# Choosing the first experts one head at a time in a two-layer hybrid block, and copying the keys out of PSUM by ScalarE

## The chip, the cores and the metric

The kernel runs on one core of a Trainium2 chip. The metric is the device time of one execution in microseconds (us). It computes two layers of a backbone over 256 context tokens and 256 latent tokens; all data are float32.

## What is computed

Each layer mixes tokens (a long convolution, an RWKV recurrence and windowed attention, joined by an output projection) and then applies PEER, a feed-forward part that looks up experts. The change touches PEER alone. For a tile of 128 tokens the reference does this:

```python
def chunk(xc):
    q = (xc @ wq).reshape(PEER_CHUNK, PEER_HEADS, 2, PEER_DQ // 2)
    s1 = jnp.einsum('chd,hnd->chn', q[:, :, 0], k1).astype(jnp.float32)
    s2 = jnp.einsum('chd,hnd->chn', q[:, :, 1], k2).astype(jnp.float32)
    v1, i1 = lax.top_k(s1, PEER_TOPK)
    v2, i2 = lax.top_k(s2, PEER_TOPK)
    cand = (v1[..., :, None] + v2[..., None, :]).reshape(...)
    cidx = (i1[..., :, None] * PEER_NKEYS + i2[..., None, :]).reshape(...)
    sc, pos = lax.top_k(cand, PEER_TOPK)
    eidx = jnp.take_along_axis(cidx, pos, axis=-1)
    gate = jax.nn.softmax(sc, axis=-1)
    act = jax.nn.gelu(jnp.einsum('cd,chkd->chk', xc, u[eidx]), approximate=False)
    return jnp.einsum('chk,chkd->cd', (gate * act).astype(xc.dtype), v[eidx])
```

There are 8 heads, 128 keys in each half of a head, 16 experts per head, so 128 experts per token. Each expert is a row of 1024 floats in `u` and one in `v`. Layer 0 runs PEER for context and latent tokens (4 tiles of 128), layer 1 for the latent tokens alone (2 tiles): 6 tiles, 128 rows of each table for each.

## The kernel before

**Phases.** The program is a row of phases; in each, every engine runs an instruction list written out by `Phase.run`. A stage (`Select` is one) is a generator of steps on each engine. Between its steps, steps of the expert rows are laid: one slot of `ExpertRows` holds one `u` row and, 24 slots later (`LAG`), one `v` row. `rows` is the number of slots laid among the steps behind the first `after`, `lead` the number laid among the first `after`. No slot of a phase can be reached by an engine before the steps ahead of it in its list.

**Three choices.** `choose` runs three times: for the context tiles (starting near 357 us of the trace), for the latent tiles of layer 0 (near 1190 us), and for the latent tiles of layer 1 (near 2443 us). In the first and the third no rows run yet, as their experts are not known: they take `FIRST = dict(select=87, after=8, lead=0)`, so that 8 steps of `Select` come first and 87 slots are laid among the other 29 steps, three behind each. The second takes `lead=12`, as rows of the context tiles are still under way.

**Select.** Its 37 steps are these. In step k below 16, TensorE makes query half k (8 matmuls a tile, L1612, `queries_done`), ScalarE copies it out of PSUM (L1639, `queries_out`). Two halves share one tile of `wq` of 1 MB; the buffer has two tiles, and SyncE loads tile n once 2(n-1) halves are made (`Queries.rest`). In step k below 4 TensorE also transposes the keys of four halves (L1618), and VectorE copies them out of PSUM (L1707). From step 4 each four steps choose for a pair of heads, four pairs for token tile 0 and four for tile 1: in the first of the four TensorE makes the scores of the pair (L1630) behind query half k, ScalarE copies them (L1648) and VectorE takes the top 16 of two halves (`halves`, L1663 to L1667); in the second of the other two; in the third it adds up the candidates and takes their top 16 (`heads`, L1675 to L1677); in the fourth it works out the row numbers (`row_numbers`, L1684 to L1695) and raises `selected`; ScalarE takes Exp of the gates (L1652) and VectorE ends the softmax a step later. ScalarE's list is in order: Exp of a pair waits for VectorE, and the copies of later query halves stand behind it.

**Rows.** GpSimd issues one indirect DMA per row, 128 x 4 KB (L1813), in the order of the rows, at most 12 (`RING`) ahead of their use. It waits for `selected` at the first `u` row of each pair of heads. VectorE multiplies a `u` row with the tokens and sums up (L1884). For `v` rows, ScalarE writes a diagonal matrix (L1858) and TensorE adds by matmul (L1839), except about one in eight, which VectorE adds (L1904).

Of the kernel before, what the change touches and what calls it, by code (L numbers as in the profile page):

```python
# [19 lines left out]
ALU = mybir.AluOpType  # L20
ACT = mybir.ActivationFunctionType
AX = mybir.AxisListType

P = 128
# [1551 lines left out]
class Select(Stage):  # L1576

    steps = 37  # L1580

    def __init__(self, ph, l, w, HT, weights):
        g = self.g = ph.g
        self.l, self.w, self.HT, self.weights = l, w, HT, weights
        g.rows.pairs_chosen += 8
# [14 lines left out]
    def chosen(self, k):  # L1600

        return ((k - 4) // 16, (k - 4) % 16 // 4, (k - 4) % 4) if 4 <= k < 36 else (None, None, None)

    def tensor(self, pe):
        g = self.g
        for k in range(self.steps):
            if k < 16:
                self.weights.wait(pe, k // 2)
                if k >= 2:
                    pe.wait_ge(self.q_out, k - 1)  # L1610
                for c in range(KD):
                    mm = pe.matmul(self.qps[:, k % 2, 0:SEQ], self.weights.tile[:, k // 2 % self.weights.WB, c, (k % 2) * P:(k % 2 + 1) * P], self.HT[:, c, :], start=c == 0, stop=c == KD - 1)  # L1612
                mm.then_inc(self.q_done, 1)
            if k < 4:
                if k == 0:
                    g.keys_in.wait(pe)
                for c in range(4 * k, 4 * k + 4):
                    mm = pe.transpose(self.sps[:, k, (c % 4) * P:(c % 4 + 1) * P], self.key_rows[:, c % 2, c // 2, :], g.ident[:])  # L1618
                mm.then_inc(self.key_tp, 1)
            if k == 17:  # L1620
                pe.wait_ge(self.q_out, 16)
                broadcast_row(pe, g, self.qps, 5, 1 - self.w).then_inc(self.gate_in, 1)
            t, q, at = self.chosen(k)
            if at == 0:
                pe.wait_ge(self.key_out, 4)
                pe.wait_ge(self.q_out, 4 * q + 4)
                if t:
                    pe.wait_ge(self.s_out, q + 1)
                for c in range(4 * q, 4 * q + 4):
                    mm = pe.matmul(self.sps[:, q, (c % 4) * P:(c % 4 + 1) * P], self.QT[:, c, t * P:(t + 1) * P], self.KT[:, c, :], start=True, stop=True)  # L1630
                mm.then_inc(self.s_in, 1)
            yield

    def scalar(self, ac):
        g = self.g
        for k in range(self.steps):
            if k < 16:
                ac.wait_ge(self.q_done, k + 1)
                ac.activation(self.QT[:, k, :], self.qps[:, k % 2, 0:SEQ], ACT.Copy).then_inc(self.q_out, 1)  # L1639
            if k == 18:  # L1640
                ac.wait_ge(self.gate_in, 1)
                ac.activation(g.rows.gate[:, self.w, :], self.qps[:].rearrange("p a b -> p (a b)"), ACT.Copy).then_inc(g.rows.gate_out, 1)
            t, q, at = self.chosen(k)
            if at == 0:
                ac.wait_ge(self.s_in, 4 * t + q + 1)
                if t:
                    ac.wait_ge(self.picked, q + 1)
                ac.activation(self.sc[:, 4 * q:4 * q + 4, :], self.sps[:, q, :].rearrange("p (a b) -> p a b", a=4), ACT.Copy).then_inc(self.s_out, 1)  # L1648
            if at == 3:
                gt = g.rows.gates[:, 2 * self.w + t, 32 * q:32 * q + 32]  # L1650
                ac.wait_ge(self.shifted, 4 * t + q + 1)
                ac.activation(gt, gt, ACT.Exp).then_inc(self.exped, 1)  # L1652
            yield

    def vector(self, ve):
        g, l = self.g, self.l
        step = chained(ve, self.v_done)

        def top16(pair):
            for first in (True, False):  # L1660
                k = slice(0, 8) if first else slice(8, 16)
                for src, vals, where in pair:
                    step(ve.max(vals[:, k], src), lag=1)  # L1663
                for src, vals, where in pair:
                    step(ve.max_index(where[:, k], vals[:, k], src), lag=1)
                for src, vals, where in pair if first else ():
                    step(ve.match_replace(src, vals[:, k], src, -3.0e38), lag=1)  # L1667
            step.settle()
# [3 lines left out]

        def heads(h):
            c = slice(2 * h, 2 * h + 4)
            step(ve.tensor_copy(self.idx[:, c, :], self.idx_u[:, c, :]), lag=1)  # L1675
            half = self.val[:, c, :].rearrange("p (h s) k -> p h s k", s=2)
            step(ve.tensor_tensor(self.cand[:, h:h + 2, :].rearrange("p h (a b) -> p h a b", a=16), half[:, :, 0, :].unsqueeze(3).to_broadcast([P, 2, 16, 16]),  # L1677
                                  half[:, :, 1, :].unsqueeze(2).to_broadcast([P, 2, 16, 16]), ALU.add))
            top16([(self.cand[:, x, :], self.top[:, x, :], self.pos[:, x * 16:x * 16 + 16]) for x in (h, h + 1)])

        def row_numbers(t, q):
            s32, h = slice(32 * q, 32 * q + 32), slice(2 * q, 2 * q + 2)
            gt = g.rows.gates[:, 2 * self.w + t, s32].rearrange("p (h k) -> p h k", h=2)
            ve.tensor_tensor(gt, self.top[:, h, :], self.top[:, h, 0:1].to_broadcast([P, 2, 16]), ALU.subtract).then_inc(self.shifted, 1)  # L1684
            step(ve.tensor_scalar(self.part_u[:, 0, :], self.pos[:, s32], 4, None, ALU.logical_shift_right))
            step(ve.tensor_scalar(self.part_u[:, 1, :], self.pos[:, s32], 15, None, ALU.bitwise_and))
            step(ve.tensor_copy(self.part[:], self.part_u[:]))
            lists = self.idx[:, 4 * q:4 * q + 4, :].rearrange("p (h s) k -> p h s k", s=2)
            h4 = self.hot[:].rearrange("p (h k) j -> p h k j", h=2)
            for s in range(2):  # L1690
                step(ve.tensor_tensor(self.hot[:], g.iota[:].unsqueeze(1).to_broadcast([P, 32, 16]), self.part[:, s, :].unsqueeze(2).to_broadcast([P, 32, 16]), ALU.is_equal))
                step(ve.tensor_tensor(h4, h4, lists[:, :, s, :].unsqueeze(2).to_broadcast([P, 2, 16, 16]), ALU.mult))
                step(ve.tensor_reduce(self.found[:, s, :], self.hot[:], AX.X, ALU.add))
            step(ve.tensor_scalar(self.found[:, 0, :], self.found[:, 0, :], float(NKEYS), float(l * NEXP), ALU.mult, ALU.add))
            ve.tensor_tensor(g.rows.experts[:, 2 * self.w + t, s32], self.found[:, 0, :], self.found[:, 1, :], ALU.add).then_inc(g.rows.selected, 1)  # L1695

        def softmax(t, q):
            gt = g.rows.gates[:, 2 * self.w + t, 32 * q:32 * q + 32].rearrange("p (h k) -> p h k", h=2)
            ve.wait_ge(self.exped, 4 * t + q + 1)
            step(ve.tensor_reduce(self.sum[:], gt, AX.X, ALU.add))  # L1700
            step(ve.reciprocal(self.sum[:], self.sum[:]))
            step(ve.tensor_tensor(gt, gt, self.sum[:].unsqueeze(2).to_broadcast([P, 2, 16]), ALU.mult))

        for k in range(self.steps):
            if k < 4:
                ve.wait_ge(self.key_tp, k + 1)
                ve.tensor_copy(self.KT[:, 4 * k:4 * k + 4, :], self.sps[:, k, :].rearrange("p (a b) -> p a b", a=4)).then_inc(self.key_out, 1)  # L1707
            last_t, last_q, last_at = self.chosen(k - 1)
            if last_at == 3:
                softmax(last_t, last_q)  # L1710
            t, q, at = self.chosen(k)
            if at == 0:
                ve.wait_ge(self.s_out, 4 * t + q + 1)
                halves(4 * q)
# [3 lines left out]
            elif at == 2:  # L1718
                heads(2 * q)
            elif at == 3:  # L1720
                row_numbers(t, q)
            yield
# [14 lines left out]
class ExpertRows:  # L1737
# [60 lines left out]
    def gather(self, po):  # L1798
# [200 lines left out]
def choose(nc, g, l, w, H, rows):  # L1999

    with ExitStack() as st:
# [6 lines left out]
        with phase(nc, g) as ph:  # L2008
            ph.run(Select(ph, l, w, HT, weights), rows=rows["select"], after=rows["after"], lead=rows["lead"])

# [87 lines left out]
```

## Time and profile before

| what | us |
|---|---|
| median of 3 runs (lowest, highest) | 3229.42 (3226.52, 3246.45) |
| the profiled execution: its own time | 3228.53 |
| its span, first to last instruction | 3226.6 |
| busy: PE / DVE / POOL / ACT | 2357.6 / 2046.5 / 1716.9 / 608.3 |
| GpSimd idle until VectorE's experts are chosen, 3 times | 420.0 |

The profile shows one execution. Busy time counts instructions that compute; idle time is put down to what ended it. PE is TensorE, DVE VectorE, ACT ScalarE, POOL GpSimd, SP SyncE. A timeline line gives start, duration, engine, source line and operation, output and inputs with shapes, the count of merged instructions, and in square brackets the idle time ahead of it and its releaser.

### The profile page before, as it was taken

Reading aid. Unit: us, or ns where it says so; the run is one execution under the profiler, and the core shown is the slowest. Engines: PE = TensorE matmul, PEld = TensorE weight load, DVE = VectorE, ACT = ScalarE, POOL = GpSimd, SP = SyncE. Lnnn points to the kernel's source line nnn. Section 1 sums busy time; section 2 is a strip of 40 time slices with the busy share of each in tenths; the row PEclk is TensorE's granted clock in tenths of the full one; section 3 lists DMA queues with packets and bytes.
Section 4 is the critical chain, followed back from the end, with each engine's and each line's share of the span. In section 5 each row is a group of like instructions: output and inputs, shape, how many; then the busy total and the mean of one; then the engine's idle time right before and its main releaser. Section 6 shows DMA issues by size and latency. Waiting matters only on the chain. (4 is left out here: it accounts for less than half of the span.)

```text
span 3226.6 us, 35827 instructions
## 1 busy us (share of the span) xinstructions
PE 2357.6 (73%) x12623; PEld 1301.4 (40%) x12623; DVE 2046.5 (63%) x4512; ACT 608.3 (19%) x1448; POOL 1716.9 (53%) x1559
## 2 busy tenths in 40 slices
PE   6958857678768878866558698489588566566666
PEld 3746542245335536422125354146466322222222
DVE  2354399856887857887456776433543988666664
ACT  1332111121241211211011222013321111110111
POOL 0000067766676754777657777510000687777775
PEclk9979888989988989988779899789699789988888
DMA  6224289999997987999989989962013899999998
GB/s 225 89 100 172 81 289 358 348 379 403 342 330 275 365 304 285 358 345 348 406 339 383 361 318 374 404 229 87 1 55 113 307 342 353 400 408 389 408 409 339
DMA packets 296652, 953.52 MB, mean 296 GB/s; under 512 B 28468, under 2 KB 87066, under 8 KB 289948
## 3 DMA queue, kind: packets, MB, share of 16 engines
q0 software_dynamic: 221184, 805.40, 66.1%
q1 hardware_dynamic: 73596, 143.15, 12.5%
q10 hardware_dynamic: 1696, 2.67, 0.2%
q8 instruction: 103, 1.69, 0.2%
q14 instruction: 73, 0.60, 0.0%
HBM read 950.07 MB, written 1.05 MB: 295 GB/s over the span
## 5 line engine op out<-in xcount | busy, mean ns | idle before, releaser
L1839 PE MATMUL expert_sum<-expert_rows,diag 128*128 128x512 f32 x2240 | 1245.3, 695 | 548.1 <-DMA expert_rows<-in_peer_v,experts 479.9
L1813 POOL DMA_INDIRECT expert_rows<-in_peer_u,experts x768 | 848.0, 1104 | 799.8 <-DVE experts L1695 420.0
L1813 POOL DMA_INDIRECT expert_rows<-in_peer_v,experts x768 | 862.5, 1123 | 307.0 <-issue 206.8
L1839 PEld LDWEIGHTS expert_sum<-expert_rows,diag 128*128 128x128 f32 x2240 | 449.1, 217 | 1232.5 <-DMA expert_rows<-in_peer_v,experts 782.8
L1884 DVE CUSTOM_DVE_ANT_0 expert_rows<-expert_rows,H 128x1024 f32<-128x1024 f32 x512 | 618.0, 1224 | 239.9 <-DMA expert_rows<-in_peer_u,experts 224.7
L1884 DVE CUSTOM_DVE_ANT_0 expert_rows<-expert_rows,mix 128x1024 f32<-128x1024 f32 x256 | 308.5, 1224 | 116.5 <-DMA expert_rows<-in_peer_u,experts 90.2
L1904 DVE SCALAR_TENSOR_TENSOR side_sum<-expert_rows,weight,side_sum 128x1024 f32<-128x1024 f32 x202 | 259.6, 1285 | 73.1 <-DMA expert_rows<-in_peer_v,experts 70.5
L1858 ACT ACTIVATE diag<-ident,weight 128x128 f32<-128x128 f32 x560 | 193.6, 391 | 471.8 <-DVE weight L1890 200.8
L573 PE MATMUL z_ps<-HT,w_in_ring 128*128 128x256 f32 x1184 | 268.6, 386 | 5.5 <-PEq L218 3.7
L573 PEld LDWEIGHTS z_ps<-HT,w_in_ring 128*128 128x128 f32 x1184 | 228.8, 194 | 55.8 <-issue 22.0
L1612 PE MATMUL query_ps<-HT,S 128*128 128x256 f32 x768 | 184.7, 399 | 30.8 <-DMA S<-in_peer_wq 22.9
L1612 PEld LDWEIGHTS query_ps<-HT,S 128*128 128x128 f32 x768 | 153.2, 202 | 62.6 <-DMA S<-in_peer_wq 24.5
L1071 POOL MEMSET chunk_keep<- 128x256 f32 x4 | 1.3, 320 | 275.3 <-SPq L218 142.0
L1519 PE MATMUL mixed_ps<-w_out,mix 128*128 128x512 f32 x192 | 89.1, 626 | 0.0
L1663 DVE MAX8 half_vals<-scores 128x8 f32<-128x128 f32 x192 | 46.1, 282 | 42.1 <-ACT scores L1648 41.4
L1851 ACT ACTIVATE dots<-dots 128x16 f32<-128x16 f32 x48 | 10.3, 215 | 331.0 <-DVE side_sum L1904 230.7
L1884 DVE DVE_READ_ACCUMULATOR2_ANT dots<- 128x1 f32 x768 | 62.6, 82 | 0.0
L1519 PEld LDWEIGHTS mixed_ps<-w_out,mix 128*128 128x128 f32 x192 | 38.5, 203 | 52.5 <-issue 52.5
L1639 ACT ACTIVATE QT<-query_ps 128x256 f32<-128x256 f32 x48 | 18.3, 382 | 210.3 <-PE query_ps L1612 210.3
L604 DVE SCALAR_TENSOR_TENSOR S<-expert_rows,par,S 128x256 f32<-128x256 f32 x24 | 11.6, 485 | 72.7 <-ACT S L589 72.7
L1652 ACT ACTIVATE gates<-gates 128x32 f32<-128x32 f32 x24 | 5.5, 229 | 275.0 <-DVE gates L1684 274.9
L399 PE MATMUL mod_ps<-mod_w,cond 128*32 128x512 f32 x256 | 45.4, 789 | 14.6 <-DMA mod_w<-in_mod_w 14.6
(514 smaller groups left out, 2649.2 us busy)
## 6 DMA issues: line engine op xcount, KB each, us to landing
w_in_ring<-in_w_in SPq DMA_DIRECT2D x25, 1536.0 KB, 10.5
mod_w<-in_mod_w SPq DMA_DIRECT2D x32, 1024.0 KB, 11.8
S<-in_peer_wq SPq DMA_DIRECT2D x24, 1024.0 KB, 6.6
expert_rows<-in_mod_w SPq DMA_DIRECT2D x16, 1024.0 KB, 5.1
w_out<-in_w_out SPq DMA_DIRECT2D x12, 1024.0 KB, 9.2
expert_rows<-in_peer_u,experts POOLq DMA_INDIRECT x768, 9.0
expert_rows<-in_peer_v,experts POOLq DMA_INDIRECT x768, 6.6
dft<-in_k_dft SPq DMA_DIRECT2D x3, 1024.0 KB, 10.2
```

What stands on the lines that cost most here:

```text
L399: mm = pe.matmul(self.ps[32 * q:32 * q + 32, n // KD, :], self.g.cond[:, k, :], self.w[:, n % self.WB, q * BANK:(q + 1) * BANK], start=k = ...
L573: mm = pe.matmul(self.ps[:, i % 4, :], self.weights.tile[:, m % WB, k, (j % CW) * P:(j % CW + 1) * P], self.HT[:, k, :], start=k == 0, sto ...
L604: step(ve.scalar_tensor_tensor(out=s, in0=self.z[:, c % self.ZB, 0:SEQ], scalar=g.par[:, l, cw + j:cw + j + 1], in1=s, op0=ALU.mult, op1=A ...
L1519: mm = pe.matmul(self.ps[:, t, j, :], g.mix[:, k, t * P:(t + 1) * P], g.w_out[:, k, j * BANK:(j + 1) * BANK], start=k == 0, stop=k == KD - 1)
L1612: mm = pe.matmul(self.qps[:, k % 2, 0:SEQ], self.weights.tile[:, k // 2 % self.weights.WB, c, (k % 2) * P:(k % 2 + 1) * P], self.HT[:, c, ...
L1639: ac.activation(self.QT[:, k, :], self.qps[:, k % 2, 0:SEQ], ACT.Copy).then_inc(self.q_out, 1)
L1663: step(ve.max(vals[:, k], src), lag=1)
L1813: po.indirect_dma_start(out=self.ring[:, r.n % RING, :], out_offset=None, in_=g.tables[r.table], in_offset=bass.IndirectOffsetOnAxis(ap=se ...
L1839: mm = pe.matmul(self.acc[:, j, :], self.diag[:, v.rank % DIAGS, :], self.ring[:, v.n % RING, j * BANK:(j + 1) * BANK], start=first, stop= ...
L1858: ac.activation(self.diag[:, v.rank % DIAGS, :], g.ident[:], ACT.Copy, scale=self.weight[:, buf, k:k + 1]).then_inc(self.diag_done, 1)
L1884: ve.tensor_tensor_reduce(row, row, self.H[u.tile], 1.0, 0.0, ALU.mult, ALU.add, self.dots[:, buf, k:k + 1]).then_inc(self.by_ve, 1)
L1904: o = ve.scalar_tensor_tensor(out=self.side[:], in0=row, scalar=w, in1=self.side[:], op0=ALU.mult, op1=ALU.add)
```

## The change

In the first and the third choice (`alone`, where `lead` is 0), heads 0 and 1 of token tile 0 are each chosen alone, in steps 2 and 3 and in steps 4 and 5, and no longer as a pair in steps 4 to 7. TensorE makes the scores of head 0 in step 2 ahead of that step's query half, and those of head 1 in step 4 behind it. The functions `heads`, `row_numbers` and `softmax` take a number of heads n; `selected` now counts heads. `after` becomes 4 in `FIRST`, so that the 87 slots are laid among the last 33 steps. GpSimd waits for `selected` head by head. In all three choices ScalarE, not VectorE, copies the transposed keys out of PSUM. The core of the diff:

```diff
     def chosen(self, k):
-        return (...) if 4 <= k < 36 else (None, None, None)
+        return (...) if 4 + 4 * self.alone <= k < 36 else (None, None, None)
+    def head_alone(self, k):
+        return ({2: 0, 4: 1}.get(k), {3: 0, 5: 1}.get(k)) if self.alone else (None, None)

     # TensorE
+            head = self.head_alone(k)[0]
+            if head == 0:
+                keys(k)
+                pe.wait_ge(self.key_out, 1)
+                pe.wait_ge(self.q_out, 2)
+                scores(0, (0, 1))
             if k < 16:
+                queries(k)
+            if k < 4 and head != 0:
+                keys(k)
+            if head == 1:
+                pe.wait_ge(self.q_out, 4)
+                scores(0, (2, 3))

     # ScalarE
+            head, taken = self.head_alone(k)
+            if head == 0:
+                keys_out(k)
+                scores_out(0)
             if k < 16:
                 ac.wait_ge(self.q_done, k + 1)
                 ac.activation(self.QT[:, k, :], ..., ACT.Copy).then_inc(self.q_out, 1)
+            if k < 4 and head != 0:
+                keys_out(k)
+            if head == 1:
+                scores_out(1)
+            if taken is not None:
+                gt = g.rows.gates[:, 2 * self.w, 16 * taken:16 * taken + 16]
+                ac.wait_ge(self.shifted, taken + 1)
+                ac.activation(gt, gt, ACT.Exp).then_inc(self.exped, 1)

     # VectorE
         for k in range(self.steps):
-            if k < 4:
-                ve.wait_ge(self.key_tp, k + 1)
-                ve.tensor_copy(self.KT[:, 4 * k:4 * k + 4, :], ...).then_inc(self.key_out, 1)
+            alone, taken = self.head_alone(k - 1)[1], self.head_alone(k)
+            if alone is not None:
+                softmax(0, alone, alone + 1, 1)
+            if taken[0] is not None:
+                ve.wait_ge(self.s_out, taken[0] + 1)
+                halves(2 * taken[0])
+                if taken[0]:
+                    ve.sem_inc(self.picked, 1)
+            if taken[1] is not None:
+                heads(taken[1], 1)
+                row_numbers(0, taken[1], 1)

     # top 16: with one head each instruction waits for the one before it
-                    step(ve.max(vals[:, k], src), lag=1)
+                    step(ve.max(vals[:, k], src), lag=1 - single)

     # GpSimd
-            if r.table == 0 and r.k % 32 == 0:
-                po.wait_ge(self.selected, pair + 1)
+            if r.table == 0 and r.k % 16 == 0:
+                po.wait_ge(self.selected, 8 * r.order + r.k // 16 + 1)

-            ph.run(Select(ph, l, w, HT, weights), ...)
+            ph.run(Select(ph, l, w, HT, weights, not rows["lead"]), ...)
-FIRST = dict(select=87, after=8, lead=0)
+FIRST = dict(select=87, after=4, lead=0)
```

## Rows read from the trace of the kernel before

**Rows 1.** Windows by stage: busy time (instructions), granted PE clock, DMA share, GB/s.

```profile
407.00:440.00 33.00, 21.64 (x91) 18.09 (x90) 26.79 (x85) 2.41 (x7) 25.25 (x21) 0.86 0.96 362
...
470.00:642.00 172.00, 116.76 (x238) 43.62 (x237) 154.98 (x456) 28.89 (x70) 135.03 (x114) 0.89 0.94 343
2493.00:2727.00 234.00, 150.28 (x365) 70.05 (x363) 210.48 (x629) 37.72 (x91) 172.45 (x146) 0.85 0.91 332
2727.00:2970.00 243.00, 156.34 (x272) 56.22 (x273) 144.62 (x218) 24.18 (x74) 187.20 (x184) 0.88 1.01 392
```

**Rows 2.** VectorE's waits, 407 to 642 us, then 2493 to 2728: total, times, longest.

```profile
DVE expert_rows L1884 <- DMA expert_rows<-in_peer_u,experts: 8.9, 8, 2.7
DVE half_vals L1663 <- ACT scores L1648: 8.3, 4, 3.1
...
DVE expert_rows L1884 <- DMA expert_rows<-in_peer_u,experts: 14.4, 12, 2.4
```

**Rows 3.** GpSimd's timeline: the first gather of the first and of the third choice.

```profile
407.04 1.08 POOL L1813 DMA_INDIRECT expert_rows<-in_peer_u,experts  x1 [195.49 <-DVE experts L1695]
...
2492.90 0.94 POOL L1813 DMA_INDIRECT expert_rows<-in_peer_u,experts  x1 [202.09 <-DVE experts L1695]
```

**Rows 4.** TensorE's timeline in the first choice: query half 1, scores of the first pair.

```profile
374.56 3.62 PE L1612 MATMUL query_ps<-HT,S 128*128 128x256 f32 x16
...
389.69 1.05 PE L1630 MATMUL score_ps<-KT,QT 128*128 128x128 f32 x8
```

**Rows 5.** ScalarE's timeline in the same stretch.

```profile
390.79 0.60 ACT L1648 ACTIVATE scores<-score_ps 128x512 f32<-128x512 f32 x1 [0.51 <-PE score_ps L1630]
...
401.55 1.28 ACT L1652 ACT_TABLE_LOAD   x1
```

**Rows 6.** VectorE's timeline: the first pair chosen, from its scores to its softmax.

```profile
391.42 0.49 DVE L1663 MAX8 half_vals<-scores 128x8 f32<-128x128 f32 x2 [4.28 <-ACT scores L1648]
...
396.53 0.20 DVE L1675 CAST half_idx<-half_idx_u 128x64 f32<-128x64 uint32 x1
...
402.01 0.69 DVE L1691 TENSOR_TENSOR hot<-iota,pos_part 128x512 f32<-128x512 f32 x1
...
406.57 0.19 DVE L1695 TENSOR_TENSOR experts<-found 128x32 uint32<-128x32 f32 x1
...
407.32 0.49 DVE L1663 MAX8 half_vals<-scores 128x8 f32<-128x128 f32 x2
```

**Rows 7.** VectorE's timeline: the first two rows, then the step behind the sixth.

```profile
411.77 1.22 DVE L1884 CUSTOM_DVE_ANT_0 expert_rows<-expert_rows,H 128x1024 f32<-128x1024 f32 x1 [2.02 <-DMA expert_rows<-in_peer_u,experts]
...
415.67 1.22 DVE L1884 CUSTOM_DVE_ANT_0 expert_rows<-expert_rows,H 128x1024 f32<-128x1024 f32 x1 [2.66 <-DMA expert_rows<-in_peer_u,experts]
...
424.88 0.19 DVE L1675 CAST half_idx<-half_idx_u 128x64 f32<-128x64 uint32 x1
```

**Rows 8.** TensorE's timeline: halves 9 to 11, 12, 14 and 15; third choice, half 14.

```profile
405.29 10.53 PE L1612 MATMUL query_ps<-HT,S 128*128 128x256 f32 x48
424.54 5.21 PE L1612 MATMUL query_ps<-HT,S 128*128 128x256 f32 x16 [8.72 <-DMA S<-in_peer_wq]
...
436.73 8.86 PE L1612 MATMUL query_ps<-HT,S 128*128 128x256 f32 x32 [2.64 <-DMA S<-in_peer_wq]
...
2523.73 7.17 PE L1612 MATMUL query_ps<-HT,S 128*128 128x256 f32 x32 [1.70 <-DMA S<-in_peer_wq]
```

**Rows 9.** Instructions that load query weights, third choice: durations, first and last start.

```profile
L168 SPq DMA_DIRECT2D S<-in_peer_wq x6: 367/368/368, 2464.1 to 2501.7; - x6
```

**Rows 10.** All gathers of expert rows: time from issue to landing.

```profile
DMA to landing us min/median/max: 5.2/6.6/26.7
```

**Rows 11.** The second choice: TensorE's timeline in step 1, VectorE's in step 4.

```profile
1214.06 1.96 PE L1839 MATMUL expert_sum<-expert_rows,diag 128*128 128x512 f32 x4 [0.42 <-ACT diag L1858]
...
1233.95 0.49 DVE L1663 MAX8 half_vals<-scores 128x8 f32<-128x128 f32 x2 [5.43 <-ACT scores L1648]
```

More of the change, by code:

```diff
@@ L1600, in chosen, with queries, keys, scores @@
     def chosen(self, k):
-        return ((k - 4) // 16, (k - 4) % 16 // 4, (k - 4) % 4) if 4 <= k < 36 else (None, None, None)
+        return ((k - 4) // 16, (k - 4) % 16 // 4, (k - 4) % 4) if 4 + 4 * self.alone <= k < 36 else (None, None, None)
+    def head_alone(self, k):
+        return ({2: 0, 4: 1}.get(k), {3: 0, 5: 1}.get(k)) if self.alone else (None, None)
     def tensor(self, pe):
         g = self.g
-        for k in range(self.steps):
-            if k < 16:
[L1608 to L1613, printed above, removed]
-            if k < 4:
[L1615 to L1619, printed above, removed]
+        def queries(k):
+            self.weights.wait(pe, k // 2)
+            if k >= 2:
+                pe.wait_ge(self.q_out, k - 1)
+            for c in range(KD):
+                mm = pe.matmul(self.qps[:, k % 2, 0:SEQ], self.weights.tile[:, k // 2 % self.weights.WB, c, (k % 2) * P:(k % 2 + 1) * P], self.HT[:, c, :], start=c == 0, stop=c == KD - 1)
+            mm.then_inc(self.q_done, 1)
+        def keys(k):
+            if k == 0:
+                g.keys_in.wait(pe)
+            for c in range(4 * k, 4 * k + 4):
+                mm = pe.transpose(self.sps[:, k, (c % 4) * P:(c % 4 + 1) * P], self.key_rows[:, c % 2, c // 2, :], g.ident[:])
+            mm.then_inc(self.key_tp, 1)
+        def scores(t, columns):
+            for c in columns:
+                mm = pe.matmul(self.sps[:, c // 4, (c % 4) * P:(c % 4 + 1) * P], self.QT[:, c, t * P:(t + 1) * P], self.KT[:, c, :], start=True, stop=True)
+            mm.then_inc(self.s_in, 1)
+        for k in range(self.steps):
+            head = self.head_alone(k)[0]
[4 more added lines that the diff above has]
+                scores(0, (0, 1))
+            if k < 16:
+                queries(k)
[4 more added lines that the diff above has]
+                scores(0, (2, 3))
@@ L1627, in tensor @@
                 if t:
[L1628 to L1631, printed above, removed]
+                    pe.wait_ge(self.s_out, q + 1 + self.alone)
+                scores(t, range(4 * q, 4 * q + 4))
             yield
@@ L1681, in row_numbers @@
[L1681 to L1689, printed above, removed]
-            for s in range(2):
[L1691 to L1702, printed above, removed]
-        for k in range(self.steps):
-            if k < 4:
-                ve.wait_ge(self.key_tp, k + 1)
-                ve.tensor_copy(self.KT[:, 4 * k:4 * k + 4, :], self.sps[:, k, :].rearrange("p (a b) -> p a b", a=4)).then_inc(self.key_out, 1)
+            step(ve.tensor_tensor(self.cand[:, h:h + n, :].rearrange("p h (a b) -> p h a b", a=16), half[:, :, 0, :].unsqueeze(3).to_broadcast([P, n, 16, 16]),
+                                  half[:, :, 1, :].unsqueeze(2).to_broadcast([P, n, 16, 16]), ALU.add))
@@ new lines, in softmax @@
+        def softmax(t, first, count, n=2):
+            gt = g.rows.gates[:, 2 * self.w + t, 16 * first:16 * first + 16 * n].rearrange("p (h k) -> p h k", h=n)
+            ve.wait_ge(self.exped, count)
+            step(ve.tensor_reduce(self.sum[:, 0:n], gt, AX.X, ALU.add))
+            step(ve.reciprocal(self.sum[:, 0:n], self.sum[:, 0:n]))
+            step(ve.tensor_tensor(gt, gt, self.sum[:, 0:n].unsqueeze(2).to_broadcast([P, n, 16]), ALU.mult))
+        for k in range(self.steps):
+            alone, taken = self.head_alone(k - 1)[1], self.head_alone(k)
[9 more added lines that the diff above has]
+                row_numbers(0, taken[1], 1)
@@ L2008, in choose @@
         with phase(nc, g) as ph:
-            ph.run(Select(ph, l, w, HT, weights), rows=rows["select"], after=rows["after"], lead=rows["lead"])
+            ph.run(Select(ph, l, w, HT, weights, not rows["lead"]), rows=rows["select"], after=rows["after"], lead=rows["lead"])
 def program(nc, dram, out):
```

51 lines of the change are left out of this document (36 added, 15 removed).

## The prediction

> **What bounds the kernel now.** I read the windows by stage first. In the first and the third choice VectorE is busy for 154.98 of 172 us and for 210.48 of 234 us, while the DMA engines are at a share of 0.94 and 0.91 and move 343 and 332 GB/s; behind the third choice the share is 1.01 at 392 GB/s and VectorE is busy for 144.62 of 243 us [rows 1]. So each choice is set by VectorE, with the DMA close behind it, and the stretch that ends the program by the DMA. The waits agree: over the whole first choice, from the first gather on, VectorE waits 8.9 us for rows and 8.3 us for scores, and 14.4 us for rows in the third [rows 2]. The rest of its gaps are those between instructions that depend on each other. Next comes the start. GpSimd issues the first gather at 407.04 us, after an idle time of 195.49 us, and at 2492.90 us after 202.09 us [rows 3]. The two starts have the same form, so I work out the first and count it twice. Phases follow each other and none of the later work has a clock time of its own: what a choice ends earlier, the rest begins earlier.
>
> **Head 0.** TensorE ends query half 1 at 374.56 + 3.62 = 378.2 us [rows 4]. Behind it stand two groups of transposes and four score matmuls. The transposes take some 0.45 us a group (half 1 and its keys follow each other by 3.9 us, of which 3.45 is the half), the scores half of the 1.05 us of eight [rows 4]; they end near 379.6. ScalarE has by then three key copies of 512 columns to make, each 0.60 us like the copy of the scores [rows 5]; the third ends near 379.9, and the copy of head 0's scores near 380.2. VectorE begins there and not at 391.42 [rows 6]. Its `halves` for one head is half of 391.42 to 396.53, 2.55 us. `heads` for the pair is the time from 396.53 to about 401.2, 4.7 us [rows 6]; for one head I take half of it, 2.35, and 0.55 for what doesn't halve (the cast, and five instructions that now wait one by one), 2.9. `row_numbers` for the pair is some 5.5 us up to 406.7. Six of its instructions have 512 elements at 0.69, and those of 32 elements take 0.19; by a line between the two, 256 elements take 0.42, so six of them save 1.6 and one head takes 3.8 us. Sum 380.2 + 2.55 + 2.9 + 3.8 = 389.45. The gather starts 0.3 us behind the end of that instruction (406.57 + 0.19 against 407.04 [rows 3, 6]), near 389.8: **17.2 us earlier**.
>
> **Head 1.** Now TensorE's list sets the time. Halves 2 and 3 with their keys and half 4 take 3.9 us each from 379.5 and end near 390.6; head 1's scores are in PSUM at 391.2 and copied at 391.65, hardly other than the pair's scores before (391.42 [rows 6]). ScalarE's Exp of head 0 and its table load of 1.28 us [rows 5] fit ahead of that. VectorE ends head 0's softmax at 390.1, idles 1.5 us, and ends `halves` of head 1 at 394.2. Two rows are laid behind this step. Before, the first two rows could be used 4.7 and 8.6 us after the first gather's start (411.77 and 415.67 against 407.04 [rows 3, 7]). The same from 389.8 gives 394.5 and 398.4: a wait of 2.6 us that was 2.66 before. A row occupies VectorE for 1.15 us. Then come 2.9 + 3.8 for head 1 (to 406.3), three rows (409.7), softmax 0.6 and two rows (412.6), three rows (416.1). VectorE stands at the next pair at 416.1 with ten rows done. Before, at 424.88 it had done half a pair (5.15 us) and six rows [rows 7]. The ten rows less that work are 11.5 - 12.05 = -0.55 us. So it is 424.88 - 416.1 - 0.55 = **8.2 us** ahead, if the scores are there. The nine microseconds between 17.2 and 8.2 are not lost, they never were to be had: VectorE has the same choices to make, plus some 4 us for splitting a pair in two (1.1 + 2.1 + 0.6), and head 1's scores come no earlier than the pair's.
>
> **The scores of the next pair.** They stand behind query half 8 in TensorE's list, and half 8 needs tile 4 of the weights. That load is issued when half 5 is made, at 390.6 + 0.5 + 3.5 = 394.6 us, now 4.8 us after the first gather. Before, the two loads that met the gathers were those of tiles 6 and 7. Tile 6 was issued at 408.8 (a third into the 10.53 us from 405.29) and used at 424.54: 15.7 us. Tile 7 was issued at 415.8 and used at 436.73, 20.9 us; in the third choice that load was issued at 2501.7 and used at 2523.73, 22.0 us [rows 8, 9]. I bound tile 4 by 15.7 and 22.0, and take 17.7, by its distance from the first gather (4.8 us, where tile 6 had 1.8 and tile 7 8.8). It is there at 412.3; half 8 takes 5.2 us as it did after a stall [rows 8], the scores and their copy 1.4 more: 418.9. VectorE waits 2.8 us. **Gain per choice 8.2 - 2.8 = 5.4 us**, with ends of 1.1 and 7.4 for landings of 22.0 and 15.7. ScalarE's Exp of head 1, ahead of query copies 6 and 7, waits for VectorE until about 403 and is hidden behind that load. The pair after it (step 12) is reached near 447; its tile 6 is issued near 422, when VectorE uses a row every 2.6 us and the DMA has room, so I cost it at nothing; a landing of 20 us again would cost 1.
>
> What the gathers and loads do to each other can also be reckoned from a rule. The gathers moved 362 GB/s at a share of 0.96 [rows 1], so the load of 1 MB shared the engines with a backlog. The Trainium skill (DMA: Bandwidth & Descriptors, section "Queues, rings and completion order") says that each DMA engine takes turns between the queues, a packet at a time; if a packet is a row of 4 KB for a gather and 1 KB for a weight load, an estimate for the tile is five parts in 362 GB/s, 14.5 us, and the sum would be 8.2 per choice with no wait at all. The trace's 15.7 to 22.0 is longer, and I go by it.
>
> **Fewer rows per step.** 87 slots over 33 steps are 2.6 a step and no longer 3. Of the 14.4 us that VectorE waits for rows in the third choice about 5 lie at its first three rows; the other 9 could shrink. I bound this at 0 to 4.6 us a choice and take 0, as the DMA share there is above 0.9 either way.
>
> **The keys by ScalarE.** In the two choices costed above, the four copies leave VectorE while it is idle: worth nothing by themselves, they are in the sum already. In the second choice VectorE waited for scores 5.43 us at step 4, while TensorE already waited 0.42 us for a diagonal of ScalarE [rows 11]. Four copies of 0.60 us now stand ahead of the diagonals, each also waiting for the transposes. Ends: 4 x 0.9 = 3.6 us lost, if TensorE waits each time, and 2 us won, if rows freed earlier by VectorE help later; I take 1 us lost, since of four steps only one had no slack.
>
> **The sum** is 2 x 5.4 - 1 = 9.8 us. The profiled execution took 3228.5, 0.9 below the median, so the median becomes 3229.4 - 9.8 = 3219.6, taken as **3219.5** (-0.3%).
>
> **Rivals.**
> (a) The DMA sets the choices as it sets the end. Then all of the 17.2 us by which gathers start sooner comes through: 2 x 17.2 = 34.4, time 3195. For it: shares of 0.94 and 0.91. Against: 343 and 332 GB/s where 392 is possible, and VectorE's few waits for rows. Chance 0.08.
> (b) The weight load starves. VectorE's lead of 8.2 us is gone once tile 4 is usable later than 417.7 us, 23.1 us after its issue. The longest landing in the trace is 26.7 [rows 10]: 421.3, scores at 427.9, a wait of 11.8, a loss of 3.6 per choice; with the second choice's 1, 8.2 us slower, time 3237.5. For it: longer under more backlog (15.7, then 20.9), and every row behind this wait waits too. Against: VectorE itself slows the gathers by the full ring. Chance 0.14.
> (c) The change doesn't do what it says: rows start earlier but are given back within the choice, by waits for scores in steps 8 and 12 and by row landings; time 3226 to 3232. Chance 0.16.
> The forecast, a gain of 4 to 18 us, has 0.62.
>
> **Range.** From the low end of the forecast with no tile wait and a good part of the spared row waits, 2 x (8.2 + 4) = 24, so 3205, to (c) and the milder half of (b), 3232. A measurement of this kernel can't tell less than about 1% (32 us) from no change: only (a) passes that bound, by 2 us, and something unforeseen. Faster 0.07, within 1% 0.90, slower 0.03.
>
> **What would show it.** Head 0's first gather some 17 us sooner after query half 1 (near 390 us); head 1's scores where the pair's were; the first idle time of VectorE behind the tenth row, ended by ScalarE's scores, of 1 to 7 us; last `experts` of the choice about 5 us sooner; later phases of unchanged length, and a last stretch at 390 GB/s as before. It is wrong if `experts` of later pairs come as early as the first gather does (a), or no earlier than before (b, c), or if the second choice is longer by more than 4 us.

## The result, and the profile after

The changed kernel takes 3181.28 us (median of 4 runs, 3171.58 to 3184.67) where the kernel before takes 3232.53 (four runs; three of them gave the 3229.42 that the forecast starts from): a ratio of 0.9838, 95% interval 0.9816 to 0.986, or some 51 us less. The forecast was 3219.5 with a range that ended at 3205: the sign was right, the size was not, and the time lies outside the range. The profiled execution took 3171.58 us, at the low end of its runs.

The start came as worked out. Timelines of GpSimd, TensorE and VectorE in the first choice of the changed kernel (start, duration, engine, line and operation, idle time ahead and its releaser):

```profile
389.79 1.08 POOL L1869 DMA_INDIRECT expert_rows<-in_peer_u,experts  x1 [178.35 <-DVE experts L1743]
...
408.07 6.56 PE L1617 MATMUL query_ps<-HT,S 128*128 128x256 f32 x16 [7.02 <-DMA S<-in_peer_wq]
...
391.21 0.49 DVE L1709 MAX8 half_vals<-scores 128x8 f32<-128x128 f32 x2 [1.21 <-ACT scores L1668]
...
416.19 0.49 DVE L1709 MAX8 half_vals<-scores 128x8 f32<-128x128 f32 x2 [1.51 <-ACT scores L1694]
```

The first gather stands at 389.79 us against 407.04 [rows 3], VectorE uses the first row at 394.33, and it reaches the next pair after a wait of 1.51 us, at 416.19. By the prediction's own account it is then 8.1 us ahead (424.88 - 416.19 - 0.55). The next norm, which ends the choice, stands at 628.1 us against 657.1, 29 us sooner. So 21 us were won where the prediction saw nothing. The times between the last instructions of `row_numbers` of successive pairs show where (worked out from the timeline, us; pair 1 ends with head 1, and the last four pairs are those of token tile 1):

| first choice | pair 1 to 2 | 2 to 3 | 3 to 4 | 4 to 5 | 5 to 6 | 6 to 7 | 7 to 8 |
|---|---|---|---|---|---|---|---|
| before | 32.0 | 30.0 | 30.5 | 33.3 | 35.7 | 35.5 | 36.1 |
| changed | 35.9 | 28.7 | 28.3 | 31.3 | 28.9 | 30.0 | 30.1 |

The third choice has the same pattern, and from its norm to the final one it takes 26 us less (747.1 against 773.4); the second choice was 7 us shorter in this execution.

**What paces them** can be read from GpSimd. Its waits in the first choice, from the first gather to the norm, first of the changed kernel, then of the kernel before; total, times, longest:

```profile
POOL expert_rows L1869 <- issue: 43.0, 141, 0.3
POOL expert_rows L1869 <- DVE dots L1940: 16.5, 7, 4.7
...
```

```profile
POOL expert_rows L1813 <- issue: 43.6, 143, 0.3
POOL expert_rows L1813 <- DVE dots L1884: 17.3, 6, 4.7
...
```

"issue" is 0.3 us behind every gather, waiting for nothing. What is left over is a wait of 16 to 17 us for ring space, early in the choice. Windows with the gathers' busy time and count on GpSimd (then clock, DMA share, GB/s): the first choice and the stretch from the third choice to the end, before:

```profile
407.00:657.00 250.00, 186.95 (x157) 0.85 0.91 331
2492.00:3206.00 714.00, 539.29 (x512) 0.86 0.98 377
```

and changed:

```profile
389.00:628.00 239.00, 176.75 (x155) 0.93 0.97 355
2444.00:3149.00 705.00, 534.32 (x512) 0.88 1.00 386
```

Before, 187 us of gathers, 47 of issue gaps (157 x 0.3) and 17 of waits fill the 250 us: GpSimd issues one gather after another through the whole choice, and through all that follows the third one (539 + 154 + 19 = 712 of 714). It is the chain that nothing hides. VectorE's few waits for rows [rows 2] don't say otherwise, as much of the lateness reaches it by another way. TensorE waits for `v` rows throughout (407 to 657 us):

```profile
PE expert_sum L1839 <- DMA expert_rows<-in_peer_v,experts: 60.1, 43, 5.0
```

The scores of each pair of tile 1 stand in TensorE's list right behind such a matmul, and VectorE's 8.3 us of waits for scores [rows 2] all lie at those four pairs; in the changed kernel they are gone. Three slots a step are six gathers, and six gathers take 6 x 1.49 = 8.9 us, 36 us a pair; 2.6 slots take 31 at that pace.

In GpSimd's own sum the changed kernel starts 17 us sooner and takes 12 us less from there: gathers are busy for 177 us and not 187, 1.14 us each and not 1.19, and the waits for ring space are nearly as before (16.5 us). Why the gathers came out shorter was not tried.

### The profile page after: what moved, and what is told of

Read it like the earlier page. It is cut to its first block and busy times, and to the rows that moved or that the text cites. A ratio compares the mean times of both kernels' runs of the same rounds, so it can differ in the third digit from the quotient of the medians.

```text
span 3169.5 us, 35915 instructions
## 1 busy us (share of the span) xinstructions
PE 2338.1 (74%) x12623; PEld 1294.5 (41%) x12623; DVE 2041.1 (64%) x4534; ACT 615.6 (19%) x1464; POOL 1706.2 (54%) x1559
## 3 DMA queue, kind: packets, MB, share of 16 engines
HBM read 950.07 MB, written 1.05 MB: 300 GB/s over the span
## 5 line engine op out<-in xcount | busy, mean ns | idle before, releaser
L1895 PE MATMUL expert_sum<-expert_rows,diag 128*128 128x512 f32 x2240 | 1225.8, 684 | 512.3 <-DMA expert_rows<-in_peer_v,experts 453.7
L1869 POOL DMA_INDIRECT expert_rows<-in_peer_u,experts x768 | 858.6, 1118 | 742.5 <-DVE experts L1743 388.8
L1869 POOL DMA_INDIRECT expert_rows<-in_peer_v,experts x768 | 841.2, 1095 | 321.2 <-issue 202.2
L1895 PEld LDWEIGHTS expert_sum<-expert_rows,diag 128*128 128x128 f32 x2240 | 440.2, 212 | 1179.4 <-DMA expert_rows<-in_peer_v,experts 732.6
L604 DVE SCALAR_TENSOR_TENSOR S<-expert_rows,par,S 128x256 f32<-128x256 f32 x24 | 11.6, 485 | 70.3 <-ACT S L589 70.3
L1539 DVE TENSOR_TENSOR gated<-mixed_ps,gate 128x1024 f32<-128x1024 f32 x6 | 7.3, 1225 | 72.7 <-PE mixed_ps L1519 72.7
```

The lines of the kernel that those rows point to most:

```text
L604: step(ve.scalar_tensor_tensor(out=s, in0=self.z[:, c % self.ZB, 0:SEQ], scalar=g.par[:, l, cw + j:cw + j + 1], in1=s, op0=ALU.mult, op1=A ...
L1869: po.indirect_dma_start(out=self.ring[:, r.n % RING, :], out_offset=None, in_=g.tables[r.table], in_offset=bass.IndirectOffsetOnAxis(ap=se ...
L1895: mm = pe.matmul(self.acc[:, j, :], self.diag[:, v.rank % DIAGS, :], self.ring[:, v.n % RING, j * BANK:(j + 1) * BANK], start=first, stop= ...
```

## The experiments

Three theories stood after the result. **P**: gathers have a pace (1.4 to 1.5 us each in a choice), and what the change won is that it lays ten slots in steps 4 to 7, so that fewer remain for each later step. **S**: the gain is the earlier start of the gathers. **K**: it is the move of the keys to ScalarE. Later, on what sets the pace: **B** the bytes, **G** GpSimd's issue, **V** VectorE alone; **E** says that rows gain the more, the earlier they are laid; on what makes a gather long: **L** VectorE's instructions with two tensors of SBUF, **D** the DMA engines.

### The keys alone

```diff
-            if k < 4:    # VectorE
-                ve.wait_ge(self.key_tp, k + 1)
-                ve.tensor_copy(self.KT[...], self.sps[...]).then_inc(self.key_out, 1)
+            if k < 4:    # ScalarE, behind the copy of query half k
+                ac.wait_ge(self.key_tp, k + 1)
+                ac.activation(self.KT[...], self.sps[...], ACT.Copy).then_inc(self.key_out, 1)
```

> The kernel before with one part of the change alone: ScalarE copies the keys out of PSUM, in all three choices. Theory P (pace of the gathers: what the change won lies in how the slots of expert rows are laid among the steps): 3229 to 3236, within 3 us of the kernel before; the second choice keeps its length of 457 us between its norm and the next within 3 us. Theory K (the keys): the second choice, which was 7 us shorter in the changed kernel, is shorter here too, and the time is 5 to 8 us below the kernel before.

Ratio to the kernel before 1.0015 (0.9992 to 1.0038), 3235.3 against 3237.2 us. The second choice took 460 us. The keys are worth nothing that can be measured, and the 7 us of the second choice are not theirs. What they are stays open.

### The head start without the slots

```diff
-FIRST = dict(select=87, after=4, lead=0)
+FIRST = dict(select=87, after=8, lead=0)
```

> The changed kernel with after=8 in FIRST again: heads 0 and 1 are chosen alone and the first gathers start as early as in the changed kernel, but the slots are laid behind step 8, three a step. Theory P: the pairs of token tile 1 take 35 to 36 us each again and not 30, the first choice ends no more than 8 us before its time in the kernel before, total 3213 to 3232. Theory S (the earlier start of the gathers comes through, 17 us a choice or more, as the DMA is the bound from the first gather on): total 3195 or less.

Ratio 0.9985 (0.9961 to 1.001): 3228.6 us. The first gather came at 388.6 us, but the pairs of tile 1 took 33 to 39 us again and the norm came at 656.1. GpSimd's waits from the first gather to the norm:

```profile
...
POOL expert_rows L1869 <- DVE dots L1940: 42.7, 9, 16.6
```

42.7 us of waits for ring space where the kernel before has 17.3: the 12 buffers fill, and GpSimd stands still until VectorE comes to its first slot. The whole head start is given back: from norm to norm the first choice takes 300.0 us, before 299.7. (The profiled execution, 3257.11 us, is the slowest of ten, but what it lost lies behind the third choice.) S falls.

### The slots without the head start

```diff
-FIRST = dict(select=87, after=8, lead=0)
+FIRST = dict(select=87, after=8, lead=0, front=(5, 24))   # 24 slots in the 5 steps behind step 8
-        for some, among in ((marks[:after], lead), (marks[after:], rows - head)):
+        early = after + front[0]
+        for some, among in ((marks[:after], lead), (marks[after:early], front[1]), (marks[early:], rows - head - front[1])):
 ...
```

> The kernel before, with the first pair chosen as a pair and the first gather at 407 us, but the 87 slots of the first and third choice laid otherwise: 24 among the five steps behind step 8, the other 63 among the 24 steps behind those (2.6 a step and not 3). Theory P: the pair that ends near 439 us ends near 445, and the later ones take 30 us each and not 36, so each choice ends 15 to 20 us sooner, total 3190 to 3202. Theory S: nothing starts earlier, total 3226 to 3236.

Ratio 0.9922 (0.9898 to 0.9946), 3208.4 us: 25 us less, half of what the change wins, with the pair still chosen as a pair. The pairs of tile 1 took 29 to 32 us. GpSimd's waits in the choice:

```profile
...
POOL expert_rows L1814 <- DVE dots L1885: 2.7, 2, 2.1
```

The wait for ring space went from 17.3 to 2.7 us, and the first choice, norm to norm, from 299.7 to 287.9. The profiled execution, 3219.26 us, is among the slowest of its nine runs: from the third norm to the final one it took 772.5 us, before 773.4, as what its third choice won was lost behind it, where gathers took 1.03 us and not 1.00. P's number (15 to 20 us a choice) was too high: it priced the pairs, when with gathers of one length the saving can't be more than GpSimd's waits. Slots are worth laying where GpSimd would wait, and the head start is what makes four more such steps; neither half wins all of it alone.

### The changed kernel with the keys on VectorE

```diff
-                keys_out(k)          # ScalarE
+            if k < (3 if self.alone else 4):
+                keys_out(k)          # VectorE
```

> The changed kernel with VectorE copying the keys out of PSUM again (in the first and third choice the last group behind head 0's row numbers, so that it delays nothing). Theory P: 3176 to 3186, as the changed kernel. Theory K: 5 us or more above the changed kernel.

3179.85 us, ratio 0.9833 (0.9801 to 0.9866), as the changed kernel. K falls from this side too.

### Half the bytes of v

```diff
-            po.indirect_dma_start(out=self.ring[:, r.n % RING, :], out_offset=None, in_=g.tables[r.table],
+            cols = D // 2 if r.table else D
+            rows = g.tables[r.table].rearrange("n (a d) -> (n a) d", a=2) if r.table else g.tables[r.table]
+            po.indirect_dma_start(out=self.ring[:, r.n % RING, 0:cols], out_offset=None, in_=rows,
```

> The kernel before, with gathers of v that bring 512 columns of a row and not 1024 (the other half of each v row is what the buffer held, so the sums are not those of the reference). The number of gathers, of their 128 row indices and of all instructions stays. Theory B (the bytes pace the gathers): in token tile 1 of the first and third choice a pair moves 9.4 MB and not 12.6, and takes 31 to 32 us, VectorE's own work, and not 35 to 36. Theory G (GpSimd's own issue paces them): the pairs keep 35 to 36 us.

One run, 3232.6 us, with the kernel before at 3236.8 (median of 7). The pairs of tile 1 took 35 to 38 us. The windows of before's choice [rows 1, the one from 470 us] and of a stretch behind the third choice (PE, PEld, DVE, ACT, POOL busy, clock, DMA share, GB/s):

```profile
470.00:642.00 172.00, 115.51 (x232) 42.63 (x231) 151.97 (x451) 28.89 (x70) 136.01 (x112) 0.89 0.80 252
2680.00:2923.00 243.00, 158.10 (x252) 58.77 (x252) 132.26 (x203) 22.30 (x70) 192.42 (x167) 0.81 0.83 269
```

The DMA engines are at 0.80 and not 0.94 and move 252 GB/s and not 343, and GpSimd is busy for 136 us as before. In the choice a quarter of the bytes gone changes nothing: B falls there, G stands. The equal total shows nothing by itself. Up to the third norm this execution is 46 us ahead (2397.7 against 2443.6), most of it where rows run beside the other stages, and behind that norm it loses 50: outside the two choices the bytes may well count. The DMA share of 0.91 to 0.94, on which the prediction leaned in "with the DMA close behind it", is no sign of a bound there.

### More slots early, and more slots

```diff
-FIRST = dict(select=87, after=4, lead=0)
+FIRST = dict(select=87, after=4, lead=0, front=(6, 24))
```

> The changed kernel with 24 of the 87 slots among the six steps behind step 4 (4 a step) and 63 among the 27 behind those (2.3 a step and not 2.6). Theory P (the pace of the gathers counts only where it is slower than VectorE's own work): the changed kernel is at VectorE's pace already, pairs of tile 1 take 28 to 29 us and the early ones that much longer, total within 6 us of the changed kernel. Theory E (the earlier the rows the better): 10 us or more below it.

3179.4 us (ratio 0.9842, 0.9807 to 0.9877): no change against the changed kernel, with pairs of tile 1 at 28 to 30 us. What the later pairs gained the earlier ones paid (41.4 us for the second pair, where the changed kernel has 35.9). E falls.

```diff
-        choose(nc, g, 1, 1, H[0], none | FIRST)
+        choose(nc, g, 1, 1, H[0], none | FIRST | dict(select=99))
```

> The changed kernel with 99 slots in the third choice, 3 a step on 33 steps, and 12 fewer in the stretch behind it. Theory P: the pairs of tile 1 take 35 to 36 us again and the choice is 20 to 28 us longer, while the stretch behind it is some 31 us shorter; total 3170 to 3184. Theory V (VectorE alone sets the choice): each pair takes 32 us, the choice is 16 us longer and the total 3160 to 3168.

3179.2 us (0.9823, 0.9778 to 0.9867). The pairs of tile 1 took 35 to 38 us again. From the first pair to the last the choice took 31 us longer (260 against 229), a little more than P had, and the stretch behind gave it back: with GpSimd the chain, it doesn't matter in which phase a gather is issued, so long as GpSimd doesn't wait. The window of the four pairs, gathers on GpSimd alone:

```profile
2569.00:2712.00 143.00, 113.96 (x96) 0.87 0.96 352
```

96 gathers in 143 us, 1.49 us each, as before. V falls.

```diff
-PLAN = [(87, 7), ..., (87, 7)]
+PLAN = [(87, 8), ..., (87, 8)]
```

> The changed kernel with all v rows of the 87 slots of the first and third choice on TensorE (8 of 8 and not 7 of 8), so that VectorE has some 7 row additions of 1.28 us fewer in each. If VectorE sets the pace in the changed kernel, each choice ends 6 to 9 us sooner and the total is 3163 to 3173; if the gathers do, it stays within 4 us of the changed kernel.

3186.9 us (0.9838, 0.9793 to 0.9884), a little more than either side had. The total is no clean test, as the profiled execution (3195.7 us, the slowest of four) lost 20 us behind the third choice; but its first choice took 270.8 us from norm to norm, the same as in the changed kernel. Windows in token tile 1 (PE, PEld, DVE, ACT, POOL busy, clock, DMA share, GB/s), the changed kernel and this one:

```profile
498.00:618.00 120.00, 80.58 (x180) 31.31 (x179) 116.07 (x352) 21.85 (x55) 94.39 (x84) 0.95 0.98 361
```

```profile
498.00:618.00 120.00, 87.85 (x190) 32.54 (x188) 109.80 (x348) 22.42 (x59) 95.00 (x83) 0.96 0.98 360
```

In the changed kernel both engines are full: VectorE waits 0.7 us in the 120, and GpSimd's 94.39 us with 0.3 behind each of 84 gathers are 119.6. With work taken from VectorE, it waits instead, 3.2 us for rows and 3.0 for scores, and GpSimd holds the pace (95.00 and 83 x 0.3, 119.9). Two limits of nearly the same length stand there, and taking away one alone wins nothing.

### What makes a gather long

GpSimd's and VectorE's timelines of the kernel before, in one stretch of the first choice:

```profile
...
556.91 0.94 POOL L1813 DMA_INDIRECT expert_rows<-in_peer_v,experts  x1 [0.31 <-issue]
558.15 1.74 POOL L1813 DMA_INDIRECT expert_rows<-in_peer_u,experts  x1 [0.30 <-issue]
560.19 1.99 POOL L1813 DMA_INDIRECT expert_rows<-in_peer_v,experts  x1 [0.30 <-PE expert_sum L1839]
...
```

```profile
557.85 1.23 DVE L1884 CUSTOM_DVE_ANT_0 expert_rows<-expert_rows,H 128x1024 f32<-128x1024 f32 x1
559.00 1.22 DVE L1884 CUSTOM_DVE_ANT_0 expert_rows<-expert_rows,H 128x1024 f32<-128x1024 f32 x1
560.14 1.22 DVE L1884 CUSTOM_DVE_ANT_0 expert_rows<-expert_rows,H 128x1024 f32<-128x1024 f32 x1
...
```

A gather that starts outside takes 0.94 us as a rule, but these two, started while VectorE is in a row's product, take 1.74 and 1.99. From 470 to 642 us, the 56 gathers that start inside a row's product or addition take 1.38 us on average, the 58 others 1.00 (counted from the two timelines). The Trainium skill states this (SBUF — State Buffer, "Who interferes with whom"): a VectorE instruction with two inputs in SBUF contends with a GpSimd instruction that reads SBUF. A gather reads its 128 row numbers there; L1884 reads the row and the tokens. That the trace agrees could still be a pattern of the schedule, so the input was taken away:

```diff
-                ve.tensor_tensor_reduce(row, row, self.H[u.tile], 1.0, 0.0, ALU.mult, ALU.add, self.dots[:, buf, k:k + 1]).then_inc(self.by_ve, 1)
+                ve.tensor_reduce(self.dots[:, buf, k:k + 1], row, AX.X, ALU.add).then_inc(self.by_ve, 1)
```

> The kernel before, with VectorE's instruction on each u row reading one tensor of SBUF and not two: it sums up the row's 1024 elements without the product with the tokens (so the sums are not the reference's), 768 times, at about the same length. Theory L (a gather that GpSimd starts while VectorE reads two tensors of SBUF is held up): the gathers' mean of 1.11 us falls to 0.95 to 1.0, the pairs of tile 1 go from 35 to 36 us to 31 to 32 (VectorE's own work), and the total is 60 us or more below the kernel before. Theory D (the long gathers are held up by the DMA engines, and meet VectorE's row instructions only by chance of the schedule): the mean stays near 1.11 and the total within 10 us of the kernel before.

3125.2 us, ratio 0.964 (0.9572 to 0.9707): 110 us less, with the VectorE instruction 1214 ns long where it was 1224. Groups of instructions, before's gathers being 1104 and 1123 ns in the mean:

```profile
L1813 POOL DMA_INDIRECT expert_rows<-in_peer_u,experts x768 | 785.8, 1023 | 844.6 <-DVE experts L1695 421.3
L1884 DVE TENSOR_REDUCE dots<-expert_rows 128x1 f32<-128x1024 f32 x768 | 915.6, 1214 | 317.4 <-DMA expert_rows<-in_peer_u,experts 283.0
L1813 POOL DMA_INDIRECT expert_rows<-in_peer_v,experts x768 | 770.6, 1003 | 312.4 <-issue 204.9
```

1536 gathers at 0.1 us less are 154 us on GpSimd; part of it came through. The mean of 1.01 us is just above L's 0.95 to 1.0. The pairs of tile 1 took 31 to 32 us, VectorE's own work. L holds, D falls. The edit takes away one more thing: L1884 also writes the product of 128x1024 back to SBUF, and the sum alone writes one column. The last two versions below tell these apart, as they keep the write and move only the input.

> The same edit in the changed kernel. Theory L: the total falls by 40 us or more against the changed kernel, and the lead of the changed kernel over the kernel before shrinks, as with shorter gathers VectorE's work sets both choices: 15 to 35 us and not 52. Theory D: the lead stays at 45 to 60 us and the total near 3180.

3118.2 us (0.9621, 0.9554 to 0.9689), 63 us below the changed kernel, and only 7 us below the same edit in the kernel before (the intervals overlap). The lead is even smaller than L's 15 to 35: once gathers are short, VectorE sets the choices (its pairs took 28 to 31 us, as in the changed kernel), and the head start has little left to win. The 7 us, uncertain as they are, are of the size of the prediction's 9.8, which were worked out as if VectorE set the choices.

### Versions that beat both

```diff
+class TokensToPsum(Stage):            # in the last phase, where rows alone run
+    ...
+    def scalar(self, ac):
+        for t in range(2):
+            ac.activation(self.to[t], self.from_sb[t], ACT.Copy).then_inc(self.copied, 1)
+    def vector(self, ve):
+        ve.wait_ge(self.copied, 2)
```

> The changed kernel; in the last stretch, where rows alone run and PSUM has room, ScalarE first copies the tokens of both tiles into PSUM, and VectorE's product with each u row reads one tensor of SBUF and one of PSUM. The work is the reference's. Theory L: in that stretch gathers started inside a row instruction fall from 1.05 us to about 1.0, the 370 gathers take 10 to 20 us less and the total is 3160 to 3172. If the DMA engines' rate is the bound there, it stays within 4 us of the changed kernel.

3171.8 us, ratio 0.9801 (0.9755 to 0.9848), nominally 9.5 us below the changed kernel, at the edge of what can be told. Gathers started inside a row instruction went from 1.026 to 1.009 us between 2690 and 3100 us: there was little to win. Within this stretch the version has its own control. The 157 gathers started inside a product, which now has one input in SBUF and still writes there, took 0.938 us, as did the 123 started outside; the 39 started inside an addition alone, which keeps two inputs in SBUF, took 1.29. So it is the input that counts, and not the write.

```diff
+                if self.alone:        # ScalarE, step 18, behind the copy of the gate
+                    ...
+                    ac.activation(self.qps[:].rearrange("p a b -> p (a b)"), g.rows.H[2 * self.w], ACT.Copy).then_inc(self.tokens_in, 1)
+            if self.alone and k == 20:    # VectorE: u rows read the tokens from PSUM from here on
+                ve.wait_ge(self.tokens_in, 1)
+                g.rows.H_now = {2 * self.w: self.qps[:].rearrange("p a b -> p (a b)")}
```

> The same, and in the first and third choice the query banks of PSUM, free from step 19 on, hold the tokens of the tile whose rows run, read by VectorE from step 20 on. The work is the reference's. Theory L: from step 20 on gathers started inside a row instruction take about 1.0 us and not 1.3; as VectorE's own work of 28 to 30 us a pair stands next, the choices gain 0 to 3 us each: total 3154 to 3172.

**3157.1 us** (3156.5 to 3162.5), ratio 0.9765 (0.9718 to 0.9811): 73 us below the kernel before and 24 below the changed one, with the work of the reference. GpSimd's window in the stretch shown above for the changed kernel (there 94.39 us for 84 gathers):

```profile
498.00:618.00 120.00, 84.07 (x85) 0.86 0.99 376
```

Gathers fall from 1.12 to 0.99 us in the mean (those started inside a row's product or addition from 1.32 to 1.01), as L has it. A pattern of the schedule can't be behind the shorter gathers: of those started with more than 0.6 us of a product left, there are 21 in the changed kernel, with a mean of 1.64 us, and 21 here, with 0.97. The pairs stay at 29 to 31 us: 31.0, 29.0, 29.9 and 30.1, the changed kernel's lengths to 0.3 us. VectorE sets them, with the same 116.1 us of work in the 120, and GpSimd now waits 11.6 us for it. So not all of the 15 us to the version before can be put down to the choices, and not all of the 24. In the profiled executions the first choice is 3 us shorter than in that version, the second 7, and the stretch from the third norm to the end 10; the second choice keeps its tokens in SBUF, so its share is not the edit's, and what the rest is stays open.

## Why the prediction was wrong

- **What bounds the kernel: wrong.** "Each choice is set by VectorE, with the DMA close behind it." In the second half of a choice it was GpSimd's issue of gathers, 24 a pair at 1.49 us. The prediction read busy shares and VectorE's waits; GpSimd's waits, which leave nothing but the 0.3 us of issue, would have shown it. POOL's 135.03 us for 114 gathers stands in [rows 1] itself: with 0.3 us behind each that is 169 of 172 us. "The stretch that ends the program by the DMA" is not borne out either: 187.20 us for 184 gathers [rows 1, last] are with their gaps 242 of 243. The 8.3 us of waits for scores were read as VectorE's own affair and were GpSimd's lateness, passed on by TensorE.
- **Head 0 and head 1: right.** First gather 389.79 us (389.8), head 1's scores at 391.21 (391.65), the wait for them 1.21 us (1.5).
- **The scores of the next pair: right in kind, a little high.** The tile came 13.9 us after its issue (394.2 to 408.07), not 17.7, so VectorE waited 1.51 us and not 2.8. By the Trainium skill (DMA: Bandwidth & Descriptors, "Queues, rings and completion order") a DMA engine takes turns between the queues, a packet at a time. The prediction's estimate from that rule, 14.5 us, came nearer than the 15.7, 20.9 and 22.0 of the three loads that it took as bounds; as its packet sizes were assumed and it would miss two of those three by 6 us or more, that may be luck.
- **Fewer rows per step: the step that failed.** Costed at 0, with 4.6 us a choice as its end. At the pace of the gathers it was 21 of the 29 us of the first choice. The reason given, a DMA share above 0.9 either way, was a wrong witness: with a quarter of the bytes away the share was 0.80 and the pace the same. The pairs of tile 1 went from GpSimd's 36 us to about 30, where VectorE's own work stands.
- **The keys by ScalarE: no loss and no gain** (1.0015, 0.9992 to 1.0038), where 1 us lost was taken.
- **The rivals.** (a) had the sum nearest to the truth (3195) with the wrong engine and the wrong reason, so its nearness is luck: the 17 us do come through, but only because slots are laid to use them; without the slots all are lost. (b) did not happen. (c) is what the head start alone does to the time, though by waits for ring space and not by waits for scores. None had GpSimd as the bound, and the range ended short of it.

## What to carry to other kernels

Before calling an engine the bound, add up its busy time, its issue gaps and its waits over one stretch for each engine: the one whose sum is the stretch is the chain, however low its busy share (GpSimd's was 0.79). Two engines can both come out full, as here after the change; then taking work from one alone wins nothing. An early start of a producer is worth only what its buffers or the consumer's program let it use: lay the consumer's work there, or it is given back as waits for ring space. Where GpSimd issues gathers, VectorE's instructions with two inputs in SBUF lengthen them; here moving one input to PSUM shortened them, and the kernel was 24 us faster (part of that unexplained), while VectorE work taken away won nothing.

## What the runs showed of the hardware

- A gather of 128 rows costs GpSimd 0.94 us and 0.3 us behind it, whether the rows have 4 KB or 2 KB; started inside a VectorE instruction of 1.22 us with two inputs in SBUF it took up to 1.99 us (470 to 642 us of the kernel before). Started inside one of the same length with one input in SBUF and one in PSUM, 158 gathers took 0.938 us (last version, 2690 to 3100 us).
- With one input in SBUF for those 768 instructions, at the same length, the program is 110 us faster (0.964).
- Not understood: with half the bytes of v the stretch from the third norm to the end was 50 us longer (823 against 773), with gathers of 1.15 us (192.42 for 167) where before's took 1.02 [rows 1, last]. The share that started inside a row instruction was the same (103 of 166, before 111 of 183), but they started earlier in it: 38 with more than 0.6 us of it left, before 11. Why the two engines fell into that step was not tried.
- The same stretch, with the rows laid alike, differs between versions in the same way: behind the third choice the changed kernel needed 474 us for 364 gathers at 1.00 us, the version with all v rows of the choices on TensorE 494 us for 365 at 1.05. Part of the spread between executions may be this; it was not tried.
